# Six whole weight units on chip for a mixture of experts, with buffers that share places and a router by token tile

### What does this kernel compute?

```python
# h = h + MoE(rms_norm(h, norm3_g)); out = rms_norm(h, final_g)
logits = (xf @ router_w + router_b).astype(jnp.float32)     # 256 x 32
top_v, top_i = lax.top_k(logits, TOP_K)                     # TOP_K = 4
gates = jax.nn.softmax(top_v, axis=-1)
...
def expert_block(args):
    xb, e = args
    h = xb @ w1[e] + b1[e]                                  # w1: 32 x 1024 x 2048
    gate, lin = jnp.split(h, 2, axis=-1)
    gate = jnp.minimum(gate, SWIGLU_LIMIT)
    lin = jnp.clip(lin, -SWIGLU_LIMIT, SWIGLU_LIMIT)
    act = gate * jax.nn.sigmoid(SWIGLU_ALPHA * gate) * (lin + 1.0)
    return act @ w2[e] + b2[e]                              # w2: 32 x 1024 x 1024
```

### Which lines change?

The half place becomes a sixth whole unit, made of four separate quarters: the buffer of masks that was half of it before, the place of the last projection's weights, a new buffer, and the place of the router's input. Unit n now always goes to place n modulo 6, so every second expert uses the same three places. The new buffer is filled and the last gain loaded early in the kernel. To make room, the expert's small buffers share places (the clamped gate stays in its PSUM bank), three small tensors go, and the scratch for DMA descriptors is set to 4096. As the clamped gate and its product now lie where the sigmoid still reads, VectorE waits for the sigmoid one step earlier. The router computes its logits turned, four groups of 32 rows side by side, and adds them with one more matmul; positions, queue, gates and gather go by tile, and the first block is handed over in two halves.

```diff
 UNIT = 4 * SLOT
-SLOTS = 5
+SLOTS = 6
+SCRATCH = 4096
 PER = 3
 UNITS_ALL = PER * E
-TURN = 5
-FIRST = 11
+TURN = 2
+TURNS = E // TURN
 PAIR = 2 * PER
 PAIR_ORDER = ((0, 0), (0, 1), (1, 0), (1, 1), (0, 2), (1, 2))
 WCOL = 256
...
-        M0 = P0
-        xe, xeT, gg, sg, ll, yy = (cut(M0 + 512 * n, 512) for n in range(6))
-        ac, acT = sg, gg
-        sel = cut(M0 + 3072, NT, BLK)
-        selg = cut(M0 + 3200, NT, P)
-        iota1, lim = cut(M0 + 3456, BLK), cut(M0 + 3520, 2)
+        M0 = P0 + SLOT
+        xeT, sg, yy = (cut(M0 + 512 * n, 512) for n in range(3))
+        ll, xe, ac, acT = xeT, yy, sg, sg
+        gg = ps[:, 4, :]
+        post = cut(R0, NT, PASSES + 1, E)
         flat = lambda v: v.rearrange("p a b -> p (a b)")
...
-        spare = (extra, cut(AR0, SLOT))
-        fing = cut(AR0, D)
-
-        def piece(k, m):
-
-            p = k % (2 * SLOTS + 1)
-            if p == 2 * SLOTS:
-                return spare[m][:, :]
-            at = (2 * (p % 2) + m) * SLOT
-            return units[p // 2][:, at:at + SLOT]
-
-        def slot_of(n):
-
-            return n if n < SLOTS else (n - 1) % SLOTS
+        more = sb("more", [P, SLOT])
+        fing = sb("fing", [P, D])
+        sixth = (extra, cut(AR0, SLOT), more, cut(P0, SLOT))
+
+        def quarter_at(n, k):
+
+            u = n % SLOTS
+            return sixth[k][:, :] if u == SLOTS - 1 else units[u][:, k * SLOT:(k + 1) * SLOT]
+
+        def transfers(n):
+
+            if n % SLOTS == SLOTS - 1:
+                return 2, 2
+            if SLOTS <= n < 2 * SLOTS:
+                return 2, 3 if n == SLOTS else 2
+            return 1, 1 if n == 3 or 2 * SLOTS <= n < 3 * SLOTS or n >= UNITS_ALL - PAIR else 0
+
+        def landings(n, half):
+
+            return sum(transfers(m)[half] for m in range(n % SLOTS, n + 1, SLOTS))
+
         rbs = sb("rbs", [P, E])
         mu1 = sb("mu1", [P, SHIFT // P])
...
+
+            def fill(n, k):
+                sp.dma_start(quarter_at(n, k), unit(n)[:, k * SLOT:(k + 1) * SLOT]).then_inc(place_landed[2 * (n % SLOTS) + k // 2], 16)
 
             def load(n, half=None):
-                sp.dma_start(*unit(n, half)).then_inc(place_landed[2 * slot_of(n) + (half or 0)], 16)
+                u = n % SLOTS
+                if u == SLOTS - 1:
+                    for k in range(4) if half is None else (2 * half, 2 * half + 1):
+                        fill(n, k)
+                elif half is None:
+                    sp.dma_start(units[u], unit(n)).then_inc(place_landed[2 * u], 16)
+                else:
+                    sp.dma_start(units[u][:, half * H:(half + 1) * H], unit(n, half)).then_inc(place_landed[2 * u + half], 16)
 
             def released(n, half=1):
...
                     sp.dma_start(rws[:, :, :], a["router_w"][0].rearrange("(k p) e -> p k e", p=P)).then_inc(sem("router_in"), 16)
                     sp.dma_start(rbs[:, :], a["router_b"]).then_inc(sem("router_in"), 16)
+                if n == 6:
+                    fill(SLOTS - 1, 2)
+                    sp.dma_start(fing[:, :], a["final_g"].unsqueeze(0).to_broadcast([P, D])).then_inc(sem("fing_in"), 16)
...
-            quarter(SLOTS, 0, 0)
+            fill(SLOTS - 1, 0)
             load(2)
             product(sp, "wo0")
             load(3, 0)
             product(sp, "wo3")
             sp.wait_ge(sem("most_squares_ready"), NT)
             load(3, 1)
-            quarter(SLOTS, 0, 1)
-
-            def load_last():
-                for n in range(UNITS_ALL - PAIR, UNITS_ALL):
-                    yield n
-                    load(n, 0)
-                    load(n, 1)
-
-            dst, src = piece(2 * SLOTS + 1, 0), unit(SLOTS, 1)[1]
-            for m in range(2):
+            fill(SLOTS - 1, 1)
+            product(sp, "expert_logits1")
+            fill(SLOTS - 1, 3)
+
+            for m in fill_in_parts(SLOTS, 0):
                 sp.wait_ge(sem("between_used"), m + 1)
-                cols = slice(m * F, (m + 1) * F)
-                sp.dma_start(dst[:, cols], src[:, cols]).then_inc(sem("unit5_rest_landed") if m else place_landed[0], 16)
-            sp.wait_ge(eused, 1)
-            quarter(SLOTS, 1, 1)
-            for n in range(SLOTS + 1, FIRST):
+            for n in range(SLOTS, 2 * SLOTS):
+                for k in range(1 if n == SLOTS else 0, 4):
+                    slot_emptied(2 * (n - SLOTS) + k // 2, k % 2)
+                    fill(n, k)
+            for n in range(2 * SLOTS, UNITS_ALL - PAIR):
+                if n < 3 * SLOTS or n % SLOTS == SLOTS - 1:
+                    for half in range(2):
+                        released(n - SLOTS, half)
+                        load(n, half)
+                else:
+                    released(n - SLOTS)
+                    load(n)
+            for n in range(UNITS_ALL - PAIR, UNITS_ALL):
+                released(n - SLOTS)
                 for half in range(2):
-                    if n == FIRST - 1 and half:
-                        for m in range(2):
-                            slot_emptied(2 * n + half - 11, m)
-                            quarter(n, half, m)
-                    else:
-                        half_unit(n, half, slot_emptied)
-            for n in range(FIRST, FIRST + SLOTS):
-                released(n - SLOTS, 0)
-                load(n)
-            for n in range(FIRST + SLOTS, UNITS_ALL - PAIR):
...
             def router(i, ks):
-                if 0 in ks:
-                    logits[i] = begin(pe, f"logit{i}")
+                name = f"expert_logits{i}"
+                o = begin(pe, name) if 0 in ks else ps[:, where[name][0], :]
                 for k in ks:
-                    ins = t.matmul(logits[i][:, 0:E], x3T[:, k, i * P:(i + 1) * P], rws[:, k, :], start=(k == 0), stop=(k == KC - 1))
+                    g = k % 4 * E
+                    ins = t.matmul(o[g:g + E, 0:P], rws[:, k, :], x3T[:, k, i * P:(i + 1) * P], start=(k < 4), stop=(k >= 4),
+                                   tile_position=(0, g), skip_group_check=True)
                 if KC - 1 in ks:
-                    done(ins, f"logit{i}")
+                    done(ins, name)
+
+            def add_logits(i):
+                taken(pe, f"expert_logits{i}")
+                done(t.matmul(begin(pe, f"logit{i}")[:, 0:E], lgT[:, i, :], identE[:, 0:E], start=True, stop=True), f"logit{i}")
 
             wo3(0, range(0, 4))
...
+            wo3(1, range(3, 5))
+            add_logits(0)
+            wo3(1, range(5, KC))
             router(1, range(0, 6))
+            pe.wait_ge(sem("mask_ready"), 1)
+            done(t.matmul(begin(pe, "pos0")[:, 0:E], tri[:, :], mask[:, 0, :], start=True, stop=True), "pos0")
+
+            def open_sums(b):
+                unit_rows = ident[:, :].bitcast(BF16)
+                t.matmul(ps[:, b, :].rearrange("p (a t) -> p a t", a=2), unit_rows[:, 0:P], unit_rows.unsqueeze(1).to_broadcast([P, 2, T]),
+                         start=True, stop=True).then_inc(sem("sums_opened"), 1)
+
+            def gather_turned(i, ks=range(KC)):
+
+                for k in ks:
+                    col = (k % 4) * P + (k // 4) * BLK
+                    ins = t.matmul(ps[:, 6, col:col + BLK], h[:, i, k * P:(k + 1) * P], sel[:, i, :], start=(i == 0 and k == 0),
+                                   stop=(i == NT - 1), skip_group_check=True)
+                if i == NT - 1 and KC - 1 in ks:
+                    ins.then_inc(sem("xe_filled"), 1)
+
+            taken(pe, "wo30")
+            open_sums(0)
             pe.wait_ge(sem("h_cols_ready"), 9)
             turn_cols("h2T3_1", [(6, 1), (7, 1)])
+            taken(pe, "wo31")
+            open_sums(1)
             taken(pe, "h2T3_1")
             router(1, range(6, KC))
-            pe.wait_ge(sem("mask_ready"), 1)
-            pos = begin(pe, "pos")
-            t.matmul(pos[:, 0:E], tri[:, :], mask[:, 0, :], start=True, stop=True)
-            t.matmul(pos[:, E:2 * E], ones[:, :], mask[:, 0, :], start=True, stop=False)
-
-            for i in range(NT):
-                taken(pe, f"wo3{i}")
-            unit_rows = ident[:, :].bitcast(BF16)
-            for b in range(4):
-                t.matmul(ps[:, b, :].rearrange("p (a t) -> p a t", a=2), unit_rows[:, 0:P], unit_rows.unsqueeze(1).to_broadcast([P, 2, T]),
-                         start=True, stop=True).then_inc(sem("sums_opened"), 1)
+            taken(pe, "logit0")
+            pe.wait_ge(sem("sel_ready"), 1)
+            gather_turned(0, range(0, 4))
+            add_logits(1)
+            gather_turned(0, range(4, KC))
+            open_sums(2)
+            taken(pe, "pos0")
+            open_sums(3)
...
 
-            taken(pe, "pos")
             pe.wait_ge(sem("sel_ready"), 2)
-            gather_turned()
-            pe.wait_ge(sem("gates_ready"), 1)
+            gather_turned(1)
...
                 v.tensor_tensor(mask[:, i, :], rest[:, i, :], lg[:, i, :], ALU.not_equal).then_inc(sem("mask_ready"), 1)
 
+            def enqueue(i):
+
```

(168 more changed lines are left out.)

62 lines of the change are left out of this document (26 added, 36 removed).

### What did one profiled run look like?

One profiled execution on the slowest core, in us unless ns is written; L12 is line 12 of the kernel. 1 busy time (PEld: TensorE's weight loads), 2 busy tenths in 40 slices (PEclk: granted clock), 3 DMA queues, 4 the chain that ended last, 5 costly groups with the idle time before them and its releaser, 6 DMA issues.

```text
span 1239.1 us, 17492 instructions
## 1 busy us (share of the span) xinstructions
PE 1195.1 (96%) x7452; PEld 569.3 (46%) x7452; DVE 311.2 (25%) x770; ACT 193.3 (16%) x365; POOL 14.5 (1%) x59
## 2 busy tenths in 40 slices
PE   8999999999999999999999999999999999999997
PEld 7887878888633333333333333333333333333333
DVE  4774362130312111211221121111122111111112
ACT  1322241121111111111111111111111111111101
POOL 4000000000000000000000000000000000000000
PEclk9999999999799999999999999999999999999999
DMA  9342226739599999999999999999999999999995
GB/s 330 138 150 76 104 70 238 308 149 381 200 403 427 426 414 428 434 428 432 433 431 434 429 434 429 435 428 435 428 435 429 434 429 434 429 434 429 428 426 222
DMA packets 31074, 445.52 MB, mean 360 GB/s; under 512 B 8560, under 2 KB 8944, under 8 KB 11440
## 3 DMA queue, kind: packets, MB, share of 16 engines
q1 hardware_dynamic: 26096, 443.74, 85.4%
q10 hardware_dynamic: 4928, 1.05, 0.4%
HBM read 443.47 MB, written 1.31 MB: 359 GB/s over the span
## 4 chain that ended last, share of the span: by engine, by line
PE 70%; DMA 24%; DVE 3%; ACT 1%; issue 1%; DVEq 0%; SPq 0%; ACTq 0%
PE ps L1561 22%; DMA ring<-in_moe_w 15%; PE ps L1603 14%; DMA arena<-in_moe_w 9%; PE ps L993 8%; PE ps L1014 7%; PE ps L1505 4%; PE ps L1479 4%; PE ps L1464 2%; PE ps L1493 1%; ACT arena L939 1%; PE ps L1028 1%; PE ps L1054 1%; PE ps L1498 1%; PE ps L1386 1%
## 5 line engine op out<-in xcount | busy, mean ns | idle before, releaser
L1561 PE MATMUL ps<-ring,arena 128*64 128x512 f32 x1248 | 275.4, 596 | 13.6 <-DMA ring<-in_moe_w 13.2
L1561 PE MATMUL ps<-arena 128*64 128x512 f32 x792 | 174.0, 593 | 8.4 <-DMA arena<-in_moe_w 8.2
L1561 PEld LDWEIGHTS ps<-ring,arena 128*64 128x64 f32 x1248 | 89.2, 138 | 195.7 <-issue 174.7
L1603 PE MATMUL ps<-ring,arena 128*64 128x512 f32 x576 | 127.7, 595 | 0.0
L931 ACT ACTIVATE arena<-arena 128x512 f32<-128x512 f32 x31 | 19.5, 630 | 680.4 <-DVE arena L2172 680.4
L2172 DVE TENSOR_SCALAR arena<-ps 128x512 f32<-128x512 f32 x31 | 21.4, 692 | 399.0 <-PE ps L1561 399.0
L1561 PEld LDWEIGHTS ps<-arena 128*64 128x64 f32 x792 | 56.4, 137 | 123.3 <-issue 109.6
L993 PE MATMUL ps<-arena,ring 128*128 128x256 f32 x448 | 98.9, 380 | 0.3 <-DVE arena L1764 0.3
L1603 PE MATMUL ps<-arena 128*64 128x512 f32 x408 | 90.7, 595 | 1.1 <-DMA arena<-in_moe_w 1.1
L993 PEld LDWEIGHTS ps<-arena,ring 128*128 128x128 f32 x448 | 84.5, 190 | 12.8 <-issue 1.4
L2185 DVE COPY arena<-ps 128x512 f32<-128x512 f32 x32 | 22.1, 692 | 235.5 <-PE ps L1603 235.5
(11 more groups left out here) (315 smaller groups left out, 871.2 us busy)
## 6 DMA issues: line engine op xcount, KB each, us to landing
ring<-in_moe_w SPq DMA_DIRECT2D x51, 4096.0 KB, 35.2
arena<-in_moe_w SPq DMA_DIRECT2D x32, 4096.0 KB, 36.6
arena<-in_moe_w SPq DMA_DIRECT2D x8, 2048.0 KB, 36.6
ring<-in_w_in SPq DMA_DIRECT2D x12, 1024.0 KB, 5.0
ring<-in_moe_w SPq DMA_DIRECT2D x6, 2048.0 KB, 37.7
ring<-in_moe_w SPq DMA_DIRECT2D x11, 1024.0 KB, 8.6
arena<-in_moe_w SPq DMA_DIRECT2D x10, 1024.0 KB, 12.0
ring<-in_wkv_x SPq DMA_DIRECT2D x8, 1024.0 KB, 4.9
```

Source lines behind the costliest of these rows:

```text
L1561: ins = t.matmul(ps[c * BLK:(c + 1) * BLK, 4 + b, :], xeT[:, col:col + BLK], w(k % 4)[:, f0:f0 + 512], start=False, stop=(k == KC - 1), sk ...
L1603: ins = t.matmul(ps[c * BLK:(c + 1) * BLK, 7, :], src[:, col:col + BLK], w(k // 2)[:, f0:f0 + 512], start=(k == 0), stop=(k == KC - 1), sk ...
```

### What were the times without the change?

| what | value |
|---|---|
| time, median of 3 runs | 1237.95 us (1234.47 to 1239.09) |
| profiled execution: its own time, and its span | 1240.79 us, 1239.1 us |
| PE busy | 1195.1 us (96%) |
| DMA: bytes moved in all | 445.52 MB |
| chain that ended last | PE 70%, DMA 24%, DVE 3%, ACT 1% |
| expert 1 on PE, from 358.62 to the next one's start at 385.90 | 27.28 us |
| matmuls of the first expert's gather x32, and of the same gather at the end of the kernel x32 | 7.09 us, 3.79 us |

### What was expected?

The prediction took the expert stage to be bound by its loads. From 1237.95 us it subtracted 4.8 us for bytes, 2 for an earlier start and 1.5 for the clock, giving about 1229.5 us, range 1223.5 to 1235.5.

### Did it help?

The kernel needs nearly the same time, 0.45% less.

| | before | after |
|---|---|---|
| median, first timing (6 runs each) | 1236.57 us (1234.47 to 1239.09) | 1230.49 us (1229.31 to 1231.19) |
| ratio, first timing | | 0.9955 (0.9941 to 0.997) |
| median, second timing (11 and 5 runs) | 1235.95 us (1234.28 to 1240.46) | 1230.12 us (1229.4 to 1232.13) |
| ratio, second timing | | 0.9943 (0.9923 to 0.9964) |
| profiled execution: its own time, span | 1240.79 us, 1239.1 us | 1231.19 us, 1229.4 us |

The changed kernel is about 0.5% faster. The two profiles lie 9.7 us apart, the medians 6.1 and 5.8 us.

The account below looks back on a forecast made before the run.

Parts of the forecast that it names:

- the case that was given 0.21: Whole kernel: a time within 0.5% of the old one, chance 0.21, against 0.74 for faster and 0.05 for slower.
- The mechanism: Expert stage: TensorE needs 27.28 us per expert, its 12.58 MB of loads 29.1 us, so the lead shrinks 1.8 us each.
- The term of the bytes: Before the first expert: 24 MB on chip instead of 22 MB takes 2.1 MB from the gapless stretch, 4.8 us at 433 GB/s.
- the strongest way to a slower end: Sixth unit in quarters: 16 units and shared buffers costing 0.9 us per unit lose 14 us, ending at 1243 us.
- The term of the start: Before the first expert: half the gather, 3.5 us, moves earlier, against about 1.8 us of VectorE work; about 2 us left.
- handing over half a block: Between gather and first layer: handing over half a block saves 0.3 us.
- The term of the clock: Around the first expert: denser matmuls may keep the clock up, 1.9 us plus some 2 us; 1.5 us counted, even chance.
- The clamp in PSUM: Expert activation chain: one step longer, but 1.8 us per expert are spare and the hidden block's turn comes 4 us later.

### Why was the prediction right in its direction and its range, and where its terms were off?

The forecast was 1229.5 us, from 1223.5 to 1235.5, 8.45 us below the three runs' median of 1237.95. Measured are 1230.49 us and a gain of 6.1 us, in a second timing 5.8 us. The first ratio, 0.9955, lies just within 0.5%, the case that was given 0.21; the second, 0.9943, just beyond. That the forecast came within 1 us is partly luck: the median of three runs from which it subtracts stood 1.4 us above the median of six, which hid part of a gain that was put 2.4 us too high. The mechanism, a stage bound by loads to which fewer bytes are left, was right; the sizes of its terms were not.

**The main cause is the sixth whole place and its early filling.** With the old router order but the six places, buffers and early loads of the change the kernel took 1231.16 us against 1235.95 us (ratio 0.9963, between 0.9949 and 0.9977), 4.8 of 5.8 us. Counted from the same point of both traces, ahead of the router, it ended 4.0 us earlier, the whole change 4.3 to 4.5 us. The new router order alone took 1234.48 us against 1235.07. The smaller scratch for DMA descriptors came with the six places and was not tried by itself.

**The loads bound the expert stage, as forecast.** The queues were busy nearly all the time from some 360 us on (0.97 or more in stretches of 20 us, but for one of 0.95), and TensorE waited 19.9 to 22.7 us in all, once per expert from about 850 us on in the changed kernel and about 770 us in the old one (its second profile, without the fall of the clock). In that profile the chain that ended last goes from a load's issue to a first layer; start and length:

```profile
1111.49 37.59 DMA ring<-in_moe_w
...
1149.12 7.09 PE ps L1561 x32
```

The rate was 430 to 432 GB/s between 500 and 1100 us. The Trainium skill, "DMA: Bandwidth & Descriptors", section "Where 436 GB/s comes from", puts the limit at 435.2 GB/s; the trace of this kernel, on one core, agrees with that, and not with its statement that about 358 binds for loads from HBM.

**The term of the bytes: forecast 4.8 us, measured about 4.** The step "that takes 2.1 MB from the stretch without gaps" was too simple, for three reasons; the measured 4 us are what they leave together.

- Bytes on chip early and places are two things. With the two extra quarters (2.1 MB) asked for only after the first expert's first rows were used, the kernel took 1232.93 us and ended 2.2 us later than the whole change, not the 4.9 us that 2.1 MB take at 430 GB/s. With all quarters early the queues have too little to do while the first expert's second layer has freed nothing yet (324 GB/s between 345 and 355 us, and 323 in the old kernel); with the two late they carry 418 there. Bytes brought in early are partly bytes that this hole would have taken.
- The places alone, without early bytes, are worth something too: that same kernel ended 2.5 us ahead of the old one with the new router, counted from the same point (1.6 us by median, 1232.93 against 1234.48). The old kernel has its half place only at first. Loads into the buffer `extra`, which was half of it, in the old kernel's second profile and after the change:

```profile
extra<-in_moe_w SPq DMA_DIRECT2D x2, 1024.0 KB, 9.6
```

```profile
extra<-in_moe_w SPq DMA_DIRECT2D x16, 1024.0 KB, 35.2
```

So from its fourth expert on the old kernel runs on five places, and the change adds a whole one. Just there its queues lose some rate (the last two columns are their busy share and GB/s); the same second profile, then the changed kernel:

```profile
400.00:420.00 20.00, 20.00 (x98) 6.52 (x92) 2.28 (x6) 1.01 (x1) 0.00 (x0) 1.00 0.98 415
420.00:440.00 20.00, 19.89 (x98) 6.78 (x96) 5.10 (x11) 3.47 (x5) 0.00 (x0) 1.00 0.97 402
```

```profile
400.00:420.00 20.00, 20.00 (x98) 6.76 (x96) 1.71 (x5) 0.17 (x1) 0.00 (x0) 1.00 1.01 428
420.00:440.00 20.00, 19.89 (x98) 6.78 (x96) 5.17 (x11) 3.44 (x5) 0.00 (x0) 1.00 1.00 426
```

The difference is 0.74 MB, 1.7 us at 430 GB/s. Each of the four profiles with the old places has such a stretch of 397 to 402 GB/s between 400 and 500 us, and none of the four with six places goes under 420. That the missing place causes it is argued from this.
- The kernels with six places lose some of it in every second expert. First layers that waited for weights, of the changed kernel and then of the old one (second profile):

```profile
1056.95 7.09 PE L1555 MATMUL ps<-ring,arena 128*64 128x512 f32 x32 [1.86 <-DMA ring<-in_moe_w]
...
1086.10 7.09 PE L1555 MATMUL ps<-arena 128*64 128x512 f32 x32 [1.64 <-DMA arena<-in_moe_w]
...
1115.46 7.09 PE L1555 MATMUL ps<-ring,arena 128*64 128x512 f32 x32 [1.87 <-DMA ring<-in_moe_w]
...
1144.60 7.09 PE L1555 MATMUL ps<-arena 128*64 128x512 f32 x32 [1.65 <-DMA arena<-in_moe_w]
```

```profile
1061.66 7.09 PE L1561 MATMUL ps<-arena 128*64 128x512 f32 x32 [1.64 <-DMA arena<-in_moe_w]
...
1119.96 7.09 PE L1561 MATMUL ps<-arena 128*64 128x512 f32 x32 [1.65 <-DMA arena<-in_moe_w]
```

Two experts take 58.51 us after the change (1115.46 - 1056.95) and 58.30 before (1119.96 - 1061.66). The long one, 29.36 us, is each time the one before which a unit of the sixth place travelled in four loads of 1 MB. Once per two experts that is 0.21 us, some 3 us over 15 such units. The rates bear it out for the whole stretch; the old kernel (second profile) and the changed one between 500 and 1100 us:

```profile
500.00:1100.00 600.00, 578.67 (x2758) 194.39 (x2752) 109.10 (x235) 73.51 (x106) 0.00 (x0) 1.00 1.00 432
```

```profile
500.00:1100.00 600.00, 581.86 (x2780) 195.99 (x2776) 111.95 (x237) 75.65 (x110) 0.00 (x0) 1.00 1.01 430
```

All four profiles with the old places show 432 GB/s there and all four with six places 430; that is about 1.2 MB, some 2.8 us, less. That the quarters cause it is argued from the alternation; a sixth place in one piece was not tried. The prediction named this as the strongest way to a slower end, with 0.9 us for each of 16 units in quarters; it is a quarter of that. But its sum put the term at nothing, and with these 3 us back the places and early bytes would have given some 7.

**The term of the start: forecast 2 us, measured 1.1 us at the first expert and 0 to 1 us at the end.** The forecast took half of the gather, 3.5 us, and set 1.8 us of other work against it. But 3.5 us is half of a gather at half clock, which most executions do not have: at full clock the whole one takes 3.79 us and the part that stays 2.00, so 1.8 us are saved. Against that the part that stays starts 0.5 us later than the whole one did (44.44 against 43.92 us after the same point), so the other work was put too high; and from its end to the first layer go 1.06 us in place of 0.86, so handing over half a block saved nothing that shows. Little even of the 1.1 us arrives: with the router's part alone TensorE started 1.07 us earlier and waited 0.9 us more for weights. Counted from the same point that kernel ended 0.2 us later than the old one, and the whole change 0.3 to 0.5 us earlier than the places alone; by median the router is worth 0.6 and 1.0 us. The places came free earlier, and the weights of the waiting layers still landed at the same time, counted from the same point. Where the loads lost that microsecond is not settled.

**The term of the clock: forecast 1.5 us as an even chance, and not present in most executions.** The half clock was read as part of the kernel before. In a second profile of the same kernel it was missing, the gather took 3.79 in place of 7.09 us, and the kernel ended 6.0 us earlier from the same point. A fall is dear (6.0 us, more than the 3.9 that the prediction named for a clock that stays up) and rare. Of 52 timed runs of the old kernel six show it in their mean clock, 0.993 or 0.994 against 0.997 to 0.999, and they took 1239.58 to 1241.35 us where the others have a median of 1235.05. A median hardly sees it, so its share of the measured gain is close to nothing. It explains why the two profiles of before and after differ by 9.7 us and a pair without it only by 4.3 to 4.5. Whether the change makes the fall less likely stays open: none of its 11 runs shows it, but neither do the seven of the kernel with the places alone and the old narrow matmuls, the ten of the old kernel with eight filler matmuls among them, or one set of ten of the old kernel as it was.

**The clamp in PSUM and the shared buffers cost nothing that shows,** as forecast: an expert that does not wait takes 27.28 us before (358.62 to 385.90) and 27.28 after (352.32 to 379.60).

### What carries over to other kernels?

When the loads bound a loop, ask at which moments the queues have too little to do, and how many places are free just before them: capacity counts there, and bytes brought in earlier may only fill places that would have been filled in a hole anyway. A microsecond gained by the engine that waits is mostly given back to the waits. Before a stretch at half clock is booked as part of the kernel, profile the kernel before twice, count from a common point of both traces, and look at the mean clock of every timed run.

### What was not expected of the hardware?

The same program was granted half the clock for some 13.6 us ahead of and into the first expert in one profile (0.98, 0.50 and 0.84 in the three stretches of 10 us from 310 us: 0.4 + 10 + 3.2 us) and none of it in another (1.00), which ended 6.0 us earlier from the same point. Six of 52 timed runs had the low mean clock of the first. And while the queues were busy without a break, the experts behind a 4 MB unit that came as four loads of 1 MB took 29.36 us in place of 29.15.
